# RMS scale applied where products leave PSUM, with the unscaled residual transposed bank by bank

## What was changed

The residual is transposed unscaled, straight from `resid`, and the gain is applied as before. The last slab of a stage is computed alone; the transposes of each part start when its banks have been added. The sums of squares are taken by ScalarE after the next stage has begun, and the scale is applied where the products of `in` leave PSUM. For the narrow products (16 rows) and for `u` the scale has to lie along the free dimension: two diagonal matrices are multiplied by ones on TensorE (`scale_spread`). The scaled tokens for `u` are made chunk by chunk during `wq`, then rounded and subtracted at its end. The top-k of unscaled scores is the same, and the scale enters in the softmax's exponent. The steps of the gates of fox and gla come some slabs later, and GpSimd splits its slabs before it computes the scale.

```diff
--- before.py
+++ after.py
@@ GpSimd, per layer @@
+                split_first(L["small"])
                 if l:
                     pool.wait_ge(s_wlo, NCH * l)
-                pool.dma_start(SK, sk_d[l]).then_inc(s_sk, 16)
...
-                norm_power(sm[:, 4:5], sm[:, 2:3])
-                norm_power(sm[:, 5:6], sm[:, 3:4])
-                split_first(L["small"])
+                norm_power(MIX_SCALE, sm[:, 2:4])
+                pool.dma_start(SK, sk_d[l]).then_inc(s_sk, 16)
...
-                norm_power(sm[:, 4:5], sm[:, 2:3])
-                norm_power(sm[:, 5:6], sm[:, 3:4])
                 split_first(L["wq"])
+                norm_power(FFN_SCALE, sm[:, 2:4])
@@ ScalarE: norm(r, power) is gone @@
+            def squares(r):
+                act.wait_ge(s_res, 4 * r + 4)
+                for tt in range(TT):
+                    ins = nc.scalar.activation(XN[:, tt, :], resid[:, tt, :], ACT.Square,
+                                               accum_out=sm[:, tt:tt + 1])
+                ins.then_inc(s_ssa, 1)
@@ evacuate @@
+                if g == 0:
+                    act.wait_ge(s_sq, L["pw"] + 1)
...
-                                             ps[:, BANKS[g % 2] + 2 * tt + nh, :], fn).then_inc(s_ev, 1)
+                                             ps[:, BANKS[g % 2] + 2 * tt + nh, :], fn,
+                                             scale=MIX_SCALE[:, tt:tt + 1]).then_inc(s_ev, 1)
@@ project_in, project_in_fox @@
                     round_slab(n, n)
+                    if n == L["small"] + 3:
+                        squares(2 * L["l"])
@@ wq on ScalarE @@
+                    if m == 0:
+                        squares(2 * l + 1)
...
+                for q in range(4):
+                    act.wait_ge(s_xt, DC * l + 2 * q + 2)
+                    nc.scalar.copy(xhi[:, 2 * q:2 * q + 2, :], XT[:, 2 * q:2 * q + 2, :]).then_inc(s_nhi, 1)
...
-                    nc.scalar.activation(EXS[tt], BESTS[tt], ACT.Exp).then_inc(s_gn, 1)
+                    nc.scalar.activation(EXS[tt], BESTS[tt], ACT.Exp, scale=FFN_SCALE[:, tt:tt + 1]).then_inc(s_gn, 1)
@@ VectorE @@
+            def residual(r, n, bank):
                 for b in range(4):
                     tt, nh = divmod(b, 2)
+                    if b < 3:
+                        dve.wait_ge(s_fin, 3 * (r - 1) + b + 1)
+                    else:
+                        dve.wait_ge(s_used, n)
+                    w = resid[:, tt, nh * 512:(nh + 1) * 512]
+                    nc.vector.tensor_tensor(w, ps[:, bank + b, :], w, ALU.add).then_inc(s_res, 1)
+
+            def row_means(r):
+                dve.wait_ge(s_ssa, r + 1)
+                ab["rows"] = mean_squares(sm[:, 2:4], sm[:, 0:2], D)
+
+            def scale_diagonals(stage):
+                dve.wait_ge(s_sq, ab["rows"])
+                scale = {"mix": MIX_SCALE, "ffn": FFN_SCALE}[stage]
+                for tt in range(TT):
+                    ins = nc.vector.tensor_scalar(DG[stage][:, tt, :], ident[:], scale[:, tt:tt + 1], None, ALU.mult)
+                ins.then_inc(s_dg, 1)
+                ab["rr"] += 1
+
+            def scale_rows(stage, bank):
+                dve.wait_ge(s_rr, ab["rr"])
+                link(nc.vector.tensor_copy(RB[stage], ps[:, bank, 0:SEQ]))
+
+            def scaled_chunk(l, c):
+                gain = PRM["ffn"] + DC * l + c
+                nc.vector.scalar_tensor_tensor(
+                    out=XT[:, c, :], in0=ps[:, c // 2, (c % 2) * SEQ:(c % 2 + 1) * SEQ],
+                    scalar=prm[:, gain:gain + 1], in1=RB["ffn"], op0=ALU.mult, op1=ALU.mult).then_inc(s_xt, 1)
+
+            def scaled_low(l, q):
+                dve.wait_ge(s_nhi, 4 * l + q + 1)
+                w = slice(2 * q, 2 * q + 2)
+                nc.vector.tensor_tensor(xlo[:, w, :], XT[:, w, :], xhi[:, w, :], ALU.subtract).then_inc(s_nlo, 1)
...
+                    if k == 2:
+                        row_means(2 * l)
+                    if k == 3 and kind != "hgrn":
+                        scale_diagonals("mix")
@@ wq on VectorE @@
                 for n in range(L["wq"] + 2, L["u"]):
+                    k = n - L["wq"]
                     split_slab(n, n)
+                    if k == 3:
+                        row_means(2 * l + 1)
+                    if k == 4:
+                        scale_diagonals("ffn")
+                    if k == 6:
+                        scale_rows("ffn", 6)
+                    if 7 <= k < 11:
+                        scaled_chunk(l, 2 * k - 14)
+                        scaled_chunk(l, 2 * k - 13)
...
                 feed()
+                for q in range(4):
+                    scaled_low(l, q)
                 feed()
@@ TensorE: last_steps(n, c, bank) and norm_transposed(r) are gone @@
+            def last_step(n, c, bank, r=None):
+                pe.wait_ge(s_lo, n + 1)
+                for b in range(4):
+                    tt, nh = divmod(b, 2)
+                    t, w = slice(tt * P, (tt + 1) * P), slice(nh * 512, (nh + 1) * 512)
+                    if b == 3 and r is not None:
+                        resid_transposed(r, 0, range(4), 2)
+                    ins = product(ps[:, bank + b, :], xhi[:, c, t], xlo[:, c, t],
+                                  hi[:, n % HI, w], lo[:, n % LO, w], False, True)
+                    ins.then_inc(s_fin if b < 3 else s_used, 1)
+                if r is not None:
+                    resid_transposed(r, 1, range(4), 3)
+                    resid_transposed(r, 0, range(4, 6), 3)
+                    resid_transposed(r, 0, range(6, 8), 4)
+                    resid_transposed(r, 1, range(4, 8), 4)
+
+            def resid_transposed(r, tt, chunks, added):
+                pe.wait_ge(s_res, 4 * r + added)
+                for c in chunks:
+                    ins = tile_transposed(c, tt, resid[:, tt, :])
+                    if tt == 1:
+                        ins.then_inc(s_tp, 1)
+
+            def scale_spread(stage, bank):
                 for tt in range(TT):
+                    ins = nc.tensor.matmul(ps[:, bank, tt * P:(tt + 1) * P], ones[:].broadcast_to([P, P]),
+                                           DG[stage][:, tt, :], start=True, stop=True)
+                ins.then_inc(s_rr, 1)
@@ project_in on TensorE @@
+                        if kind != "hgrn" and n == L["in"] + 2:
+                            pe.wait_ge(s_dg, 2 * L["l"] + 1 - (L["l"] > 2))
+                            scale_spread("mix", 1)
@@ project_out on TensorE @@
-                for c in range(DC - 2):
+                for c in range(DC - 1):
...
-                last_steps(L["out"] + DC - 2, DC - 2, BANKS[0])
+                last_step(L["out"] + DC - 1, DC - 1, BANKS[0], 2 * L["l"] + 1)
@@ TensorE, main @@
+            resid_transposed(0, 0, range(DC), 2)
+            resid_transposed(0, 1, range(DC), 4)
             for L in PLAN.layers:
                 l, kind = L["l"], L["kind"]
-                norm_transposed(2 * l)
...
-                norm_transposed(2 * l + 1)
...
+                    if c == 4:
+                        pe.wait_ge(s_dg, 2 * l + 2 - (l > 1))
+                        scale_spread("ffn", 6)
...
+                pe.wait_ge(s_nlo, 4 * (l + 1))
                 u_steps(0, SCORES_AT)
...
-                        if half == 1 and isinstance(k, int) and k >= HALF - 2:
-                            if k == HALF - 1:
-                                last_steps(k - 1 + n0, s - 1, 0)
+                        if half == 1 and isinstance(k, int) and k == HALF - 1:
+                            last_step(k + n0, s, 0, 2 * l + 2 if l < DEPTH - 1 else None)
                             return
```

More of the change, by code:

```diff
@@ L60 @@
 SMALL = {"fox": 1, "gla": 1, "hgrn": 0}
-POWERS = {"fox": 7, "gla": 6, "hgrn": 6}
+POWERS = {"fox": 5, "gla": 4, "hgrn": 4}
 HEADS = {"fox": FOX_HEADS, "gla": GLA_HEADS, "hgrn": HGRN_HEADS}
@@ L139 @@
 O_RS = 28672
+O_DG = {"mix": 29696, "ffn": 22528}
+O_RB = {"mix": 28672, "ffn": 22784}
+O_XT = 8192
 def build(nc, stream, x, prm_d, wup_d, sk_d, out):
@@ L169, in build @@
         ct = sb("ct", [P, SEQ], F32R)
+        ones = sb("ones", [P, 1])
         maskb = sb("maskb", [P, P], BF16)
@@ L180, in build @@
         s_x, s_prm, s_const = [sem(f"s_x{tt}") for tt in range(TT)], sem("s_prm"), sem("s_const")
-        s_xn, s_tp, s_xhi, s_xlo = sem("s_xn"), sem("s_tp"), sem("s_xhi"), sem("s_xlo")
-        s_fin, s_res, s_ssa, s_ss, s_sq, s_xa = (sem(n) for n in (
-            "s_fin", "s_res", "s_ssa", "s_ss", "s_sq", "s_xa"))
+        s_tp, s_xhi, s_xlo = sem("s_tp"), sem("s_xhi"), sem("s_xlo")
+        s_dg, s_rr, s_xt, s_nhi, s_nlo = sem("s_dg"), sem("s_rr"), sem("s_xt"), sem("s_nhi"), sem("s_nlo")
+        s_fin, s_res, s_ssa, s_ss, s_sq = (sem(n) for n in ("s_fin", "s_res", "s_ssa", "s_ss", "s_sq"))
         s_xh = sem("s_xh")
@@ L226, in build @@
         XN = B(O_XN, 2048).rearrange("p (t n) -> p t n", t=TT)
+        DG = {k: B(o, 2 * P).rearrange("p (t c) -> p t c", t=TT) for k, o in O_DG.items()}
```

(55 more changed lines are left out.)

## What the kernel has to compute

```python
def rms_norm(x, g):
    y = xf * lax.rsqrt(jnp.mean(xf * xf, axis=-1, keepdims=True) + EPS)
    return (y * g.astype(jnp.float32)).astype(x.dtype)
...
    for i in range(DEPTH):                       # 4 layers: fox, gla, hgrn, fox
        hn = rms_norm(h, norm_mix[i])            # h: 256 tokens x 1024
        y = fox_mixer(hn, ...)  # or gla_mixer, hgrn2_mixer: proj = hn @ w_in ... @ w_out
        h = h + y.astype(h.dtype)
        h = h + peer_mixer(rms_norm(h, norm_ffn[i]), ...)
...
def peer_mixer(x, w_q, sub_keys, u, v):
    q = (xt @ w_q)                               # 1024 -> 2048
    s = jnp.einsum('nhpd,hpkd->nhpk', q, sub_keys)
    s_top, i_top = lax.top_k(s, PEER_TOPK)
...
    gates = jax.nn.softmax(best, axis=-1)        # best: top 16 of the sums of two scores
    h = jax.nn.gelu(jnp.einsum('tpkd,td->tpk', u[eb], xb))
    y = jnp.einsum('tpk,tpkd->td', gb * h, v[eb])
```

## The kernel as it stood

| what | value |
|---|---|
| median of three | 4066.38 us |
| span of the profiled execution | 4064.1 us |
| TensorE matmul busy | 3915.7 us (96%) |
| VectorE busy | 2961.4 us (73%) |
| ScalarE busy | 1798.8 us (44%) |
| GpSimd busy | 201.7 us (5%) |
| chain that ended last | TensorE 89%, VectorE 6%, issue 3% |
| granted TensorE clock in tenths | 9 in all 40 slices |
| granted clock, 176 to 196 us (end of `out`, start of `wq`, layer 0) | 0.83 |
| first product of the program starts at | 16.41 us |
| starts of successive 128x256 products at 3240 us | 0.21 us apart |
| the same at 3243 us | 0.12 us apart |
| GpSimd low part of a slab | 2511 ns mean, 16 of them |

### Its profile

How to read it: one execution, slowest core, us unless ns; L and a number is a source line. 1 busy time by engine, 2 the same in 40 slices (tenths; PEclk the granted TensorE clock), 3 DMA queues, 4 the chain that set the end, 5 groups by cost and what they waited for, 6 DMA issues and landing times.

```text
span 4064.1 us, 80052 instructions
## 1 busy us (share of the span) xinstructions
PE 3915.7 (96%) x27668; PEld 3506.0 (86%) x27668; DVE 2961.4 (73%) x5269; ACT 1798.8 (44%) x2583; POOL 201.7 (5%) x221
## 2 busy tenths in 40 slices
PE   8899999999989999999997999999999899999999
PEld 7799998887779999788775999988887799998887
DVE  5679778865568977885558697788656679778865
ACT  5444434444444433444443444344445444434444
POOL 2000000000410000000213000000001000000000
PEclk9999999999999999999999999999999999999999
DMA  5255444555324544445531454444554254444454
GB/s 187 89 175 173 164 165 169 172 190 188 135 104 166 181 161 168 170 172 193 174 135 39 169 176 165 165 166 175 186 191 166 89 175 173 164 165 169 172 190 166
DMA packets 182349, 659.56 MB, mean 162 GB/s; under 512 B 20039, under 2 KB 20039, under 8 KB 181728
## 3 DMA queue, kind: packets, MB, share of 16 engines
q1 hardware_dynamic: 181600, 653.87, 46.7%
q0 software_dynamic: 640, 4.29, 0.3%
HBM read 657.03 MB, written 1.05 MB: 162 GB/s over the span
## 4 chain that ended last, share of the span: by engine, by line
PE 89%; DVE 6%; issue 3%; POOL 1%; ACT 1%; POOLq 0%; DVEq 0%; ACTq 0%
PE ps L1318 28%; PE ps L1320 27%; PE ps L1319 27%; PE ps L1640 3%; DVE lo L746 2%; PE ps L1629 1%; DVE big L1043 1%; DVE big L885 1%; POOL lo L394 0%; DVE big L1032 0%; PE ps L1363 0%; DVE big L787 0%; PE ps L1490 0%; DVE big L1136 0%; PE ps L1426 0%
## 5 line engine op out<-in xcount | busy, mean ns | idle before, releaser
L746 DVE TENSOR_TENSOR lo<-raw,hi 128x1024 fp32r<-128x1024 f32 x1227 | 1503.1, 1226 | 896.7 <-PE ps L1320 884.3
L494 ACT CAST hi<-raw 128x1024 fp32r<-128x1024 f32 x1243 | 1274.5, 1051 | 906.3 <-PE ps L1320 852.5
L1318 PE MATMUL ps<-xhi,hi 128*128 128x256 f32 x4632 | 1330.6, 287 | 9.2 <-DVE lo L746 6.3
L1319 PE MATMUL ps<-xlo,hi 128*128 128x256 f32 x4632 | 1316.0, 284 | 0.0
L1320 PE MATMUL ps<-xhi,lo 128*128 128x256 f32 x4632 | 1315.2, 284 | 0.0
L1318 PE MATMUL ps<-hi,xhi 128*128 128x512 f32 x2656 | 1055.8, 397 | 21.4 <-DVE xlo L1167 13.2
L1320 PE MATMUL ps<-hi,xlo 128*128 128x512 f32 x2656 | 1037.6, 391 | 0.0
L1319 PE MATMUL ps<-lo,xhi 128*128 128x512 f32 x2656 | 1036.1, 390 | 0.0
L1318 PEld LDWEIGHTS ps<-xhi,hi 128*128 128x128 f32 x4632 | 894.1, 193 | 15.6 <-DVE lo L746 10.0
L1319 PEld LDWEIGHTS ps<-xlo,hi 128*128 128x128 f32 x4632 | 894.3, 193 | 0.0
L1320 PEld LDWEIGHTS ps<-xhi,lo 128*128 128x128 f32 x4632 | 893.7, 193 | 0.0
(11 more groups left out here) (217 smaller groups left out, 2171.2 us busy)
## 6 DMA issues: line engine op xcount, KB each, us to landing
raw<-in_stream SPq DMA_DIRECT2D x1243, 512.0 KB, 3.2
big<-in_sk POOLq DMA_DIRECT2D x4, 1024.0 KB, 6.9
resid<-in_x SPq DMA_DIRECT2D x2, 512.0 KB, 3.8
out<-resid SPq DMA_DIRECT2D x1, 1024.0 KB, 4.0
prm<-in_prm POOLq DMA_DIRECT2D x1, 59.0 KB, 5.1
big<-in_wup POOLq DMA_DIRECT2D x1, 34.0 KB, 7.2
```

Source lines behind the costliest of these rows:

```text
L494: nc.scalar.copy(hi[:, base % HI, :], raw[:, k, :]).then_inc(s_hi, 1)
L746: nc.vector.tensor_tensor(lo[:, base % LO, :], raw[:, base % RAW, :], hi[:, base % HI, :], ALU.subtract).then_inc(s_lo, 1)
L1318: nc.tensor.matmul(out_, lh, rh, start=start, stop=False)
L1319: nc.tensor.matmul(out_, lh, rl, start=False, stop=False)
```

## Expected

TensorE was taken to bound the kernel, busy for 96% of the span, but idle where the change acts. 76 us at stake less 12, 6.5, 3.5 and 3 gave 51 us won: 4015 us, range 3998 to 4034.

## On the chip

New time over old: 0.9851, so faster.

The changed kernel takes 4006.62 us (median of four, 4004.5 to 4007.51) against 4066.49 us for the kernel before (median of four): ratio 0.9851, 95% interval 0.9837 to 0.9864, 59.9 us less. The profiled executions differ by 59.7 us (4064.1 and 4004.4).

The account below looks back on a forecast made before the run.

Parts of the forecast that it names:

- The scaled copies on the path: At the norms between stages: TensorE's waits for ScalarE's and VectorE's scaled copies, 18.3 and 26.8 us over eight places, go.
- The unpaired last slab: At eight stage ends: the paired slabs' wait for the second's low part goes, up to 1.5 us each, about 12 us.
- The clock: At seven stage ends: idle time costs clock, 0.9 us in transposes and about 1.4 in products each, 16 us in all.
- the slow transposes: At seven stage ends: eight transposes took 1.97 us after the long wait, 1.09 before it; 0.9 us each to win.
- The first slabs: After seven stage ends: products started 0.21 us apart instead of 0.12 for some 3 us; about 1.4 us each to win.
- What stays at a stage end: Idle time left by an addition, the wait before bank 3 and first parts: 1.7 us at seven ends, 12 us.
- The start: At the program's start: the input's landing and GpSimd's first low part keep about 6.5 us of waits.
- Added work: Seven spreads of the scale, two matmuls each, cost 3.5 us; waits for the new `u` parts cost 3 at most.
- The rival that would have made it slower: New ScalarE and VectorE work starves TensorE by 8 us or more in each of eight stages: 4076 us; slower, chance 0.03.
- The wait that was kept for `u`: After the last query product, under the key scores: TensorE waits 1 to 2 us for `u` parts, 3 at most.

## Afterwards

### Why the prediction was right

The main cause of the gain is that the RMS norm no longer stands between one stage's last product and the next stage's first. The kernel before with the norm left out, nothing in its place and all else kept took 4018.94 us against 4067.32, 48.4 of the 59.9 us. In the changed kernel the way from the first product of a stage's last two slabs to the first product of the next stage is 8.13 us; before it was 13.80.

- **The scaled copies on the path.** The prediction took 45 us of TensorE's waits for the two scaled copies as removable. They are gone from the list of waits, and the kernel with the norm left out shows that they and what they wait for carry the gain. What it didn't say is why the second wait was so long. VectorE's copy of 128x1024 took 2.82 us because GpSimd's subtraction ran beside it. With GpSimd held back until the copy was done, the copy took 0.75 us, and that kernel took 4050.04 us against 4068.14. Of the 59.9 us some 18 could thus be had with the norm still in its place.
- **The unpaired last slab.** It was sized at 12 us. With the wait of the pair put back in the changed kernel the time rose by 12.6 us to 4019.23, so the size was right. The reading behind it was not, and that part is luck. All 12 us were read from the wait for low parts of slabs, 13.9 us, but only the four ends of `out` waited there, 1.5 us each. At the four ends of `v` the pair waited 1.8 us for the low part of the expert activations, in another row of 13.2 us. Without the pair the kernel before read 8.0 and 6.2 us in these rows, 12.9 less together. The gain of unpairing holds only together with the copies' removal: unpairing alone left the kernel before at 4063.83 us against 4067.32, because the first banks were then complete only shortly before the last product, and the wait for ScalarE's copy grew from 18.3 to 27.5 us. The two parts aren't independent: about 48 us for the norm, 12 more for the unpairing once the norm is away.
- **The clock.** It was counted at 16 us, 2.3 at each of seven ends. That the clock would stay up was right: the window over a stage end shows a granted clock of 1.00 after and 0.81 before. As a part that could be had by itself it was too large. Filling the idle time with transposes of a constant kept the norm's waits and won 10.4 us (7.7 between the profiled spans). Of the 0.9 us per end that the slow transposes had cost, only 0.23 came back there, since the first product then waited 0.89 us for the tokens' low part. So most of that 0.9 us could not be had with the norm in place. The first slabs gave 7.4 us in the changed kernel and 5.8 in the one with the idle time filled, where 9.8 were counted.
- **What stays at a stage end.** 1.7 us of idle time were kept at each of seven ends, 12 us. Measured: 8.13 us less 24 matmuls at 0.227 us apart and 16 transposes at about 0.11 us leaves 0.9 us; about 0.2 us more are lost in the first slab. This term was too large by about 4 us and makes up half of the 8.9 us by which the gain was underestimated. Transposes in front of the last bank and behind it cover the additions. With all sixteen put behind the last addition the kernel took 4011.73 us, 5.1 us more.
- **The start.** The prediction kept 6.5 us of waits there, for the input and GpSimd's first low part, which puts the first product at about 10 us. It starts at 12.15, against 16.41 before, and the waits are 8.5 us: 4.5 for the input and 4.0 for the tokens' low part, not GpSimd's. ScalarE rounds the first two slabs before it takes up the tokens, and these slabs reached it at 8.05 and 9.29 us. The norm had covered that; the term was 2 us too hopeful. Another 0.7 us of the 4.3 won went in the first slab: its products started 0.21 us apart until 16.8 us of the changed kernel, nearly the whole slab, and until 19.6 us of the kernel before, little more than half of it. The lines of after, from its timeline:

```profile
8.05 1.04 ACT L504 CAST hi<-raw 128x1024 fp32r<-128x1024 f32 x1 [5.95 <-DMA raw<-in_stream]
...
9.29 1.04 ACT L504 CAST hi<-raw 128x1024 fp32r<-128x1024 f32 x1 [0.20 <-DMA raw<-in_stream]
10.25 3.02 ACT L514 ACTIVATE xhi<-ps,prm 128x256 fp32r<-128x256 f32 x8
```

- **Added work.** Seven spreads of the scale were put at 3.5 us; the two traces differ by 3.2 us there. The scaled tokens for `u` were given 3 us and cost none: `wq`'s last slab to `u`'s first takes the same time in both traces, since the key scores (3.8 us) cover them.
- **The rival that would have made it slower**, ScalarE and VectorE starving TensorE within the stages, didn't come. VectorE's low parts of slabs made TensorE wait 8.8 us after the change. The 13.9 before hold the pair's waits; the fair comparison is the kernel before with its last slab unpaired, 8.0 us. So the new work cost 0.8 us there, and not 8 us in each of eight stages. All stretches inside the stages, the spreads apart, lost 1.9 us together between the two traces.

The sum was 51 us and 59.9 came. Too small by about 4 us each were what the ends would lose of their idle time in the kernel before and what was left of it after. Before, 13.80 us less the same 24 matmuls and 16 transposes at full pace is 6.6 us of loss per end; the waits and slow transposes that were summed gave 6.0. The list counts a wait from the modelled end of a matmul (0.39 us for 128x512), while at full pace the next one starts 0.227 us after it, so each wait is about 0.2 us too short. The wait that was kept for `u` and never came adds 3 us, and the pair about 2: its stretches give 14.3 us by the traces against 12. The start took 2 to 3 us, the first slabs 1 and the cores about 2 the other way.

### To carry to other kernels

Where the engine that bounds a kernel waits for a row statistic between two products, let the raw rows go on and apply the factor where the next products leave PSUM; a scale that is constant along a row commutes with the product. Judge an arrangement such as the paired slabs only together with the chain it covers: here undoing it was worth 3.5 us, within the noise, before the chain was gone and 12.6 us afterwards. And when an instruction takes four times as long as the same form elsewhere in the trace, look at what GpSimd does beside it before you restructure: one wait more at each norm won 18 us in the kernel before.

### What the runs showed of the hardware

**VectorE blocked by GpSimd.** The same form of VectorE instruction, a product of 128x1024 float32 in SBUF with a scalar for each row or a constant, took 687 ns where GpSimd was idle and 2824 ns at eight places where GpSimd's subtraction of 128x1024 had begun 0.06 us earlier. Rows of the kernel before, groups by shape (busy us, mean ns | idle before):

```profile
L1006 DVE TENSOR_SCALAR big<-big 128x1024 f32<-128x1024 f32 x2 | 1.4, 687 | 0.0
...
L787 DVE TENSOR_SCALAR big<-resid,sm 128x1024 f32<-128x1024 f32 x8 | 22.6, 2824 | 5.3 <-POOL sm L384 5.3
```

That it is the neighbour and not the operands is shown by the run that held GpSimd back: 0.75 us for the same instruction on the same operands. The Trainium skill, in "SBUF — State Buffer", section "Who interferes with whom", says that VectorE in one of its two-port modes and GpSimd use one shared pair of ports, and that whichever issues first keeps it for its whole instruction while the other is blocked. By that rule VectorE would wait out the 2.3 us left of the first subtraction (2.34 us long at all eight places) and then need its own 0.7 us, 3.0 us in all as an estimate; 2.82 were measured, so the trace agrees but for 0.2 us. The same section says that a VectorE instruction with at most one input in SBUF, outside these two-port modes, doesn't contend. This case agrees there too: the additions that read PSUM and the residual took 692 ns before, and also after, when GpSimd's subtraction ran beside them.

**The clock and short idle times.** TensorE's granted clock fell from its upper to its lower level at all seven stage ends before, with idle times of 1.3 and 3.5 us there and eight transposes between. It didn't fall at any of them in the changed kernel, nor where all sixteen transposes stood behind the last addition and TensorE had waited 0.79 us for it. Where GpSimd was held back and the second idle time was 1.4 us it stayed up at the last of the seven ends, but fell at four of the other six. The Trainium skill, in "TensorE: Matmul & The Clock Gate", section "HAM oscillation — how this bites in real kernels", describes the same pattern: pauses long enough put the array back to its half rate and each pause is paid again by the work behind it. Here filling the pauses gave back 10.4 us, as above.
